# Order and engines of the dense front part, and the activation tables, in a one-core decoder layer

**Profile.** The page is one execution under the profiler, slowest core; times in us unless marked ns, Lnnn a source line. Parts: engine busy times, 40 slices in busy tenths (PEclk is TensorE's granted clock), DMA queues, the critical chain, the costliest instruction groups (busy, mean ns, idle before and its releaser), DMA issues.

```text
span 1907.2 us, 24704 instructions
## 1 busy us (share of the span) xinstructions
PE 1721.4 (90%) x7558; PEld 1356.4 (71%) x7558; DVE 1522.4 (80%) x1668; ACT 1230.0 (64%) x1533; POOL 386.8 (20%) x324
## 2 busy tenths in 40 slices
PE   6991779998599999999999999999999999999977
PEld 5870458853377777777777777777777777777746
DVE  2599852212699999999999999999999999999943
ACT  3442542211278787787878778777877877787752
POOL 2691224400211111111111111111111111111100
PEclk9995779999699999999999999999999999999999
DMA  7220002084299999993999769399999999999821
GB/s 281 102 89 0 1 1 88 18 304 165 81 353 377 373 360 367 377 362 101 371 372 362 257 229 354 104 371 372 360 368 378 358 363 377 371 358 368 295 66 44
DMA packets 133552, 491.12 MB, mean 258 GB/s; under 512 B 6676, under 2 KB 7316, under 8 KB 133462
## 3 DMA queue, kind: packets, MB, share of 16 engines
q1 hardware_dynamic: 121094, 445.02, 61.3%
q0 software_dynamic: 11856, 43.52, 8.6%
q10 hardware_dynamic: 576, 2.23, 0.4%
HBM read 464.54 MB, written 26.21 MB: 257 GB/s over the span
## 4 chain that ended last, share of the span: by engine, by line
DVE 39%; issue 29%; PE 23%; ACT 4%; ACTq 2%; DMA 1%; DVEq 1%; POOL 0%; SPq 0%; POOLq 0%
PE ps L1316 20%; DVE UTr L1243 17%; DVE R1r L1243 7%; DVE X L1260 3%; DVE X L1256 2%; DVE X L1255 2%; ACT R2r L891 2%; PE ps L1548 2%; DVE X L1265 1%; DVE Xr L1249 1%; PE ps L1573 1%; DVE R L1015 1%; ACTq L883 1%; ACTq L882 1%; DVE mx L1032 1%
## 5 line engine op out<-in xcount | busy, mean ns | idle before, releaser
L1243 DVE TENSOR_TENSOR UTr<-ring,R2r 128x1024 fp32r<-128x1024 f32 x560 | 650.9, 1218 | 69.0 <-ACT R2r L891 68.2
L1316 PE MATMUL ps<-R2r,R4r 128*128 128x512 f32 x1960 | 639.6, 396 | 5.7 <-DVE UTr L1243 5.7
L891 ACT ACTIVATE R2r<-ring 128x1024 fp32r<-128x1024 f32 x560 | 565.4, 1052 | 50.8 <-PE ps L1316 50.8
L1316 PE MATMUL ps<-UTr,R4r 128*128 128x512 f32 x1120 | 438.2, 391 | 0.0
L1316 PEld LDWEIGHTS ps<-R2r,R4r 128*128 128x128 f32 x1960 | 366.5, 188 | 91.4 <-DVE Xr L1249 11.2
L1316 PE MATMUL ps<-R1r,R4r 128*128 128x512 f32 x1400 | 386.4, 390 | 0.0
L1243 DVE TENSOR_TENSOR R1r<-ring,R1r 128x1024 fp32r<-128x1024 f32 x280 | 329.6, 1217 | 0.4
L1316 PEld LDWEIGHTS ps<-R1r,R4r 128*128 128x128 f32 x1400 | 262.8, 188 | 55.4
L891 ACT ACTIVATE R1r<-ring 128x1024 fp32r<-128x1024 f32 x280 | 283.1, 1047 | 10.8 <-PE ps L1316 10.7
L1316 PEld LDWEIGHTS ps<-UTr,R4r 128*128 128x128 f32 x1120 | 210.8, 188 | 45.3
L627 POOL CAST sel_c<-sel_tab 128x128 fp32r x35 | 88.3, 2524 | 620.9 <-PE ps L1316 620.9
(11 more groups left out here) (238 smaller groups left out, 1742.8 us busy)
## 6 DMA issues: line engine op xcount, KB each, us to landing
ring<-in_w_gate_up SPq DMA_DIRECT2D x128, 2048.0 KB, 11.2
ring<-in_w_down SPq DMA_DIRECT2D x64, 2048.0 KB, 9.8
ring<-in_w_in SPq DMA_DIRECT2D x9, 2048.0 KB, 9.6
ring<-in_w_o SPq DMA_DIRECT2D x2, 2048.0 KB, 8.5
ring<-in_w_ple_gate SPq DMA_DIRECT2D x2, 2048.0 KB, 13.5
X<-in_x SPq DMA_DIRECT2D x4, 512.0 KB, 6.8
ring<-in_w_attn_out SPq DMA_DIRECT2D x1, 2048.0 KB, 7.7
ring<-in_w_conv_out SPq DMA_DIRECT2D x1, 2048.0 KB, 7.7
```

What stands on the lines that cost most here:

```text
L891: nc.scalar.activation(w_hi[p % NB], raw_piece(p), ACT.Copy).then_inc(hi_ready, 1)
L1243: nc.vector.tensor_tensor(w_lo[p % NB], raw_piece(p), w_hi[p % NB].bitcast(F32), ALU.subtract).then_inc(lo_ready, 1)
L1316: return nc.tensor.matmul(o, a, b, start=start, stop=stop, **kw)
```

**Old kernel.**

- time, median of 3 runs: 1912.39 us (1911.38 to 1913.59)
- the profiled execution: time, span: 1909.04 us, 1907.2 us
- busy in the span: PE, DVE, ACT, POOL: 1721.4, 1522.4, 1230.0, 386.8 us
- one expert block, 887.17 to 924.24 us: PE, DVE, ACT busy: 37.07 us: 35.92, 35.22, 29.01 us
- 150 to 200 us: PE, DVE busy, PE clock: 14.30, 48.89 us, 0.54
- 200 to 250 us: PE, DVE busy, PE clock: 35.38, 31.32 us, 0.77
- second by-channels piece, matmuls from 31.52 us; third from 36.96 us: 24 each
- the gate and branch stretch in the chain of waits: PE from 272.07 us, 122.75 us

**Computes.**

```python
u = rms_norm(h, g_mix)
q, k, v, c_in, gate_a, gate_b = split(u @ w_in)      # u is 512 x 1024, w_in 1024 x 4608
a = diff_attention(q, k, v, ...) @ w_attn_out        # 4 heads of 2 x 64, causal, minus lambda * second softmax
b = conformer_conv(c_in, ...) @ w_conv_out           # GLU, 31-tap depthwise conv, LayerNorm, silu
h = h + (sigmoid(gate_a) * a + sigmoid(gate_b) * b) @ w_o
h = h + moe(rms_norm(h, g_ffn), ...)                 # top 4 of 32 experts, 1024 -> 2 x 1024 -> 1024
h = h + (p @ w_ple) * sigmoid(rms_norm(h, g_ple) @ w_ple_gate)
return rms_norm(h, g_final)
```

**Patch.** Each gate tile becomes a piece of its own: twelve are multiplied ahead of the attention, two in thirds between its steps, two behind it. ScalarE copies their sums to two ring slots (`g_keep`) and applies the sigmoid later. GpSimd's residuals and the convolution's taps all go to VectorE in one written-out order: from piece 10 to 27, one residual and seven taps in turn. The convolution's LayerNorm and silu move ahead of the attention. Ring slots and loads are reordered for it. Every table of ScalarE is loaded by a written instruction, and the dummy activations, that in the expert loop among them, are gone.

```diff
--- before.py
+++ after.py
@@ -72,12 +72,12 @@
-             ("ga0", cols(w_in_v, 5)), ("gb0", cols(w_in_v, 7)), ("ao", w_ao_v), ("co", w_co_v),
-             ("ga1", cols(w_in_v, 6)), ("gb1", cols(w_in_v, 8)),
+             ("ga0", cols(w_in_v, 5)), ("gb0", cols(w_in_v, 7)),
+             ("ga1", cols(w_in_v, 6)), ("gb1", cols(w_in_v, 8)), ("ao", w_ao_v), ("co", w_co_v),
              ("wo0", cols(w_o_v, 0)), ("wo1", cols(w_o_v, 1))]
     at = {name: i for i, (name, _) in enumerate(dense)}
 
-    slots = [0, 1, 2, 3, 0, 1, 2, 3, 0, 1, 2, 1, 2]
+    slots = [0, 1, 2, 3, 0, 1, 0, 1, 0, 1, 0, 4, 2]
     uses = [slots.count(s) for s in range(SLOTS)]
 
     def turn(name):
@@ -87,8 +87,12 @@
 
 
     pieces = [(name, c) for name in ("conv_a", "conv_g", "q", "k", "v") for c in range(4)]
-    for k in range(KD):
-        pieces += [(f"ga{k // 4}", k % 4), (f"gb{k // 4}", k % 4), ("ao co", k)]
+    NG = 2 * KD
+    pieces += [(name, c) for name in ("ga0", "gb0", "ga1", "gb1") for c in range(4)]
+    pieces += [("ao co", k) for k in range(KD)]
+
+
+    GA, GZ = 12, 14
...
+        g_keep = [ring[:, s, :].rearrange("p (c k s) -> p c k s", c=2, k=4) for s in (2, 3)]
...
+        def gate_bank(g):
+
+            return 3 if GA <= g < GZ else 4 + g % 2
...
+                if name == "wo0":
+
+                    sp.wait_ge(gate_mm, NG)
+                if name == "wo1":
+
+                    sp.wait_ge(o_turned, H)
+                    sp.dma_start(x_sb[:, 0:2, :], x_t[:, 0:2, :]).then_inc(x_again[0], 16)
+                    sp.wait_ge(m_ready, KD // 2)
...
-            def tap(j):
-
-                pool.wait_ge(tap_product, j + 1)
-                if j >= 2:
-                    pool.wait_ge(pool_tap, j - 1)
-                nc.gpsimd.tensor_tensor(conv[:, CT - 1, :], conv[:, CT - 1, :], sg[:, j % 4, :], ALU.add)\
-                    .then_inc(pool_tap, 1)
-
-
-            for n_piece in range(len(pieces)):
-                pool.wait_ge(d_hi_ready, n_piece + 1)
-                for w, to, k in piece(n_piece):
-                    last = nc.gpsimd.tensor_tensor(flat(d_lo[n_piece % 2][:, to], k), w,
-                                                   flat(d_hi[n_piece % 2][:, to], k).bitcast(F32), ALU.subtract)
-                last.then_inc(d_lo_ready, 1)
-
-                if 10 <= n_piece < 20:
-                    for j in tap_batch(n_piece):
-                        tap(j)
...
-            link(nc.scalar.activation(gs[:, 0:1], epsc[:, 0:1], ACT.Sqrt))
+            nc.scalar.preload_act_table(ACT.Sqrt)
...
-            def product(j):
-                if j >= 5:
-
-                    act.wait_ge(pool_tap, j - 4)
-                nc.scalar.activation(sg[:, j % 4, :], z[:, CT - 1, j:j + S], ACT.Copy,
-                                     scale=cvec[:, CT - 1, j:j + 1]).then_inc(tap_product, 1)
...
+            def keep_gate(g):
+
+                act.wait_ge(gate_mm, g + 1)
+                q, c = g // 4, g % 4
+                nc.scalar.activation(g_keep[q // 2][:, q % 2, c, :], ps[:, gate_bank(g), :], ACT.Copy)\
+                    .then_inc(gate_out, 1)
+                d_hi_out(22 + g)
+
+            for g in range(GA):
+                keep_gate(g)
+                if g == GA - 3:
+                    act.wait_ge(conv_c, CT)
+                    for t in range(CT):
+                        nc.scalar.activation(sg[:, t, :], conv[:, t, :], ACT.Square).then_inc(conv_sq, 1)
+                if g == GA - 2:
+                    act.wait_ge(conv_var, 1)
+                    nc.scalar.activation(ex[:, 0, 0, :], ps[:, 3, :], ACT.Sqrt, bias=epsc[:, 0:1], scale=1.0 / CW)\
+                        .then_inc(conv_sd, 1)
+                    nc.scalar.preload_act_table(ACT.Sigmoid)
+            for t in range(CT):
+                act.wait_ge(conv_n, t + 1)
+
+                nc.scalar.activation(sg[:, t, :], conv[:, t, :], ACT.Sigmoid,
+                                     bias=cvec[:, t, TAPS + 2:TAPS + 3],
+                                     scale=cvec[:, t, TAPS + 1:TAPS + 2])
+                nc.scalar.activation(conv[:, t, :], conv[:, t, :], ACT.Identity,
+                                     bias=cvec[:, t, TAPS + 2:TAPS + 3],
+                                     scale=cvec[:, t, TAPS + 1:TAPS + 2]).then_inc(conv_ready, 1)
+            nc.scalar.preload_act_table(ACT.Exp)
+            for t in range(CT):
+                act.wait_ge(conv_out, t + 1)
+                nc.scalar.activation(conv_hi[:, t, :], conv[:, t, :], ACT.Copy).then_inc(conv_hi_ready, 1)
...
+                if i % 6 == 4 and GA + i // 6 < GZ:
+                    keep_gate(GA + i // 6)
+                if i == NI - 1:
+                    nc.scalar.preload_act_table(ACT.Sqrt)
...
+            nc.scalar.preload_act_table(ACT.Sigmoid)
+            for g in range(GZ, NG):
+                keep_gate(g)
...
+            for half in range(2):
                 for c in range(2):
-                    nc.scalar.activation(ex[:, k % 2, c, :], ps[:, b + c, :], ACT.Sigmoid)\
-                        .then_inc(gates_sig, 1)
-                if k < KD - 1:
-                    d_hi_out(23 + 3 * k)
-                    d_hi_out(24 + 3 * k)
-
+                    act.wait_ge(gate_out, 8 * half + 4 * c + 4)
+                    part = g_keep[half][:, c, :, :]
+                    nc.scalar.activation(part, part, ACT.Sigmoid).then_inc(gates_sig, 1)
+            for k in range(2, KD):
+                d_hi_out(20 + NG + k)
...
-                    nc.scalar.activation(gs[:, 1:2], epsc[:, 0:1], ACT.Sigmoid)
                     hi(0, 1, 2, 3, 4, 5)
                     results_out(b)
-                    hi(6, 7, 8, 9, 10, 11, 12, 13)
+                    hi(6, 7, 8, 9)
+                    hi(10, 11, 12, 13)
...
+            def lo_piece(n):
+                dve.wait_ge(d_hi_ready, n + 1)
+                for w, to, k in piece(n):
+                    last = nc.vector.tensor_tensor(flat(d_lo[n % 2][:, to], k), w,
+                                                   flat(d_hi[n % 2][:, to], k).bitcast(F32), ALU.subtract)
+                last.then_inc(d_lo_ready, 1)
+
+            def z_gate(t):
+                dve.wait_ge(proj_out, CT + t + 1)
+                nc.vector.tensor_tensor(z[:, t, PAD:PAD + S], z[:, t, PAD:PAD + S], sg[:, t, :], ALU.mult)\
+                    .then_inc(z_ready, 1)
+
+            def taps(first, end):
+
+                for i in range(first, min(end, TAPS * CT)):
+                    j, t = i // CT, i % CT
+                    if j == 0:
+                        dve.wait_ge(z_ready, t + 1)
+                        nc.vector.tensor_scalar(conv[:, t, :], z[:, t, 0:S], cvec[:, t, 0:1],
+                                                cvec[:, t, TAPS:TAPS + 1], ALU.mult, ALU.add).then_inc(conv_tap, 1)
+                    else:
+                        dve.wait_ge(conv_tap, (j - 1) * CT + t + 1)
+                        nc.vector.scalar_tensor_tensor(conv[:, t, :], z[:, t, j:j + S], cvec[:, t, j:j + 1],
+                                                       conv[:, t, :], ALU.mult, ALU.add).then_inc(conv_tap, 1)
+
+            for n_piece in range(6):
+                lo_piece(n_piece)
             dve.wait_ge(setup_tr, 1)
             nc.vector.tensor_copy(cvec[:, :, :], ps[:, 4, 0:CT * (TAPS + 3)].rearrange("p (t j) -> p t j", t=CT))\
                 .then_inc(setup_out, 1)
@@ -998,24 +1006,37 @@
             dve.wait_ge(small_in, SMALL)
             link(nc.vector.tensor_tensor(lprod, lamb[:, 0:4:2, :], lamb[:, 1:4:2, :], ALU.mult))
             nc.vector.tensor_reduce(lam2[:, :], lprod, AX_X, ALU.add).then_inc(lam_dot, 1)
+            dve.wait_ge(setup_out, 1)
 
             for t in range(CT):
-                dve.wait_ge(proj_out, CT + t + 1)
-                nc.vector.tensor_tensor(z[:, t, PAD:PAD + S], z[:, t, PAD:PAD + S], sg[:, t, :], ALU.mult)\
-                    .then_inc(z_ready, 1)
-            dve.wait_ge(setup_out, 1)
-            for t in range(CT - 1):
-                dve.wait_ge(z_ready, t + 1)
-                nc.vector.tensor_scalar(conv[:, t, :], z[:, t, 0:S], cvec[:, t, 0:1],
-                                        cvec[:, t, TAPS:TAPS + 1], ALU.mult, ALU.add).then_inc(conv_tap, 1)
-            with dve.Fori(1, TAPS) as j:
-                for t in range(CT - 1):
-
-                    dve.wait_ge(conv_tap, j * (CT - 1) + (t + 2 - CT))
-                    nc.vector.scalar_tensor_tensor(conv[:, t, :], z[:, t, bass.ds(j, S)],
-                                                   cvec[:, t, bass.ds(j, 1)], conv[:, t, :],
-                                                   ALU.mult, ALU.add).then_inc(conv_tap, 1)
-            dve.wait_ge(conv_tap, TAPS * (CT - 1))
+                lo_piece(6 + t)
+                z_gate(t)
+            for n_piece in range(10, 28):
+                lo_piece(n_piece)
+                taps(7 * (n_piece - 10), 7 * (n_piece - 9))
+
+            lo_piece(28)
+            lo_piece(29)
```

(179 more changed lines are left out.)

17 lines of the change are left out of this document (removed).

**Effect.** New time over old: 0.9734, so faster.

The changed kernel took 1860.15 us (median of 4, 1860.0 to 1861.24) against 1911.89 us before (median of 4): a ratio of 0.9734 (95% interval 0.9722 to 0.9747), 51.7 us less. Forecast were 1829 us.

The account below looks back on a forecast made before the run. TensorE was taken to bound the expert block at 35.9 us, VectorE to pace 18 front pieces. Front part 45, expert loop 35 and outside table loads 3 sum to 83 us: 1912 to 1829 us, range 1806 to 1855.

Parts of the forecast that it names:

- The front part with its hole filled by gates: Ahead of W_o: gates fill TensorE's 36 us standstill before the attention; stretch ends at about 352 us, 45 us less.
- VectorE's pace: Front part: seven taps and a residual take 5.9 us against TensorE's 5.45, setting the pace of 18 pieces, costing 9 us.
- The table load in the expert loop: 35 expert blocks: without Sigmoid load and dummy (1.4 us), a block falls from 37.07 to about 36.05 us, 35 us altogether.
- Table loads outside the loop: ScalarE's table loads outside the expert loop: the change gives some 3 us.

**Why the prediction was right and wrong.**

The direction was right; the size, 83 us forecast and 52 measured, was wrong, and nearly all of the miss is one step: 35 us forecast from taking a table load out of the expert loop, 2 us measured there.

The main cause of the measured gain is that the gate tiles fill the time in which TensorE used to stand still ahead of the attention. In the profile before, it waited 36.0 us there for VectorE's taps; after, 8.8 us. The front part ended at 348.6 us instead of 397.1, 48.5 us less, and the rest of the kernel gave 0.8 us of that back in the profiled executions. With only the twelve gate tiles moved back behind the attention, and every other part of the change kept, the kernel took 1910.0 us, as before the change (1912.17 on the same chip); at most 5.9 of those 49.9 us are a weight load that this rearrangement leaves uncovered. The gates' place was needed for the gain, but not shown to be enough: the gates moved early with the old split of work between VectorE and GpSimd, in its old loop, wasn't tried.

- **The front part with its hole filled by gates, 45 us forecast: right.** It was 48.5 us. Attention's first maxima were forecast near 230 us and came at 223.9; W_o was forecast at 352 us and came at 348.6. The parts in between were each within 6 us of the forecast. The wait that the gates fill gave 27.2 us; the waits between the attention steps, 8.4 us less where two gates lie in them, and a higher mean clock (0.94 of full speed instead of 0.89, some 3.7 us) are among the rest.
- **VectorE's pace: right in itself, its cost too high.** Forecast were 5.9 us for a residual and seven taps without GpSimd, from the 4.7 us that seven taps took once GpSimd had stopped; measured were 5.77. The 9 us that this was to cost TensorE were fewer: the projections with the twelve gates ended at 211.9 us, 4 us ahead of the forecast. The forecast had no term for GpSimd's residuals left beside taps without gaps: with only the residuals back on GpSimd the kernel took 1937.7 us, slower than before the change, since one of its subtractions lasted 78.6 us, beside 116 taps. The Trainium skill says in "SBUF — State Buffer", section "Who interferes with whom", that a VectorE instruction with two SBUF inputs contends with a GpSimd instruction that reads SBUF, and in its section "SBUF: two separate sides" that whichever of the two starts first has the shared ports for the whole instruction, while the other fully blocks. The trace agrees that the two contend, and shows that GpSimd's wait can last over a whole row of VectorE instructions (78.6 us) and not only over the one in flight (0.66 us).
- **The table load in the expert loop, 35 us forecast: wrong, the failed step.** It was read from two true rows, VectorE's 2.0 us wait for ScalarE's first rounded piece behind the load, and TensorE's 1.2 us wait for VectorE's SwiGLU, and from the thought that the first made the second, so that a block without the load would fall from 37.07 to 36.05 us. The block went from 37.06 to 37.00 us; 34 of them gave 2.0 us. With the load and the dummy put back alone the kernel took 1861.3 us against 1860.15, a difference within the spread of the runs, and its blocks took 36.98 us, though ScalarE started 1.3 us later in each. The forecast followed one path through the block and took the rest as free. Two paths lead from the row transposes to the second SwiGLU, and they are equal to within 0.1 us. One goes through the load, ScalarE's first rounding and then along VectorE; in the kernel before it is on the chain of waits in 31 of 35 blocks. On the other, TensorE works off 78 matmuls (17.9 us) and so frees a weight buffer, ScalarE rounds into it (1.07 us), and VectorE takes the residual and runs through the first SwiGLU, a row of residuals and the second SwiGLU, for which TensorE waits. Taking the load out shortens only the first, so TensorE's wait only went from 1.2 to 1.1 us a block. The second path closes on itself from block to block, a ring of dependencies, and beside it lies another of the same length, on to the residual of the SwiGLU's result: with the second SwiGLU moved ahead of one residual, the kernel took 1861.65 us, as this other ring took over; with the residual of its result moved ahead of two more as well, 1816.4 us and 35.71 us a block, on TensorE alone. So with the load gone some 44 us more were to be had in the loop, by the order of VectorE's work.
- **What the load would cost in that shorter block** wasn't tried. VectorE is busy for 35.2 of 36 us in it, so a delay of 1.3 us may well count there; that is argued only.
- **Table loads outside the loop, 3 us forecast: not borne out.** The changed kernel makes 13 of them, the kernel before 10. From W_o through the loop's first pass 2.2 us were won, whose cause is open, and behind the loop 5.0 lost: 1.3 by a load that is new on the chain there, and 3.3 by matmuls in a stretch where the mean granted clock was 0.79 of full speed instead of 0.94. Whether the load brought the lower clock is open. The Trainium skill ("ScalarE: Activation LUTs", section "What ACT_TABLE_LOAD costs") gives about 1283 ns for a load and 2.66 us, with the drain, for a switch to a different set. The traces show 1283 ns as well; the load put back into the loop, of the set that is in use there already, delayed ScalarE by 1.3 us with its dummy, so nothing of the drain's size shows there.

**What to carry to other kernels.**

Before summing up what a wait costs, follow the wait of the engine that bounds the stretch back around one whole period, and look for the path that takes over when this one is cut. A step on the chain of waits is worth only its lead over the next path: the table load was on the chain in 31 of 35 blocks and worth nothing that could be measured. The same holds for rings: moving one step alone gained nothing (1861.65 us), two together 44 us.

Work without dependencies is best put where TensorE stands still for another engine; without that, the rest of this change took 1910.0 us, next to nothing less than before. When two engines contend, a row of instructions written out with no gaps can shut the other out for all its length. Here both kinds of work went to one engine, which avoided it.

**What the runs showed of the hardware.**

GpSimd's subtraction of 128x1024 from SBUF didn't share time with VectorE's back-to-back taps of two SBUF inputs: one that takes 2.40 us otherwise took 78.58 us, and the taps kept their 0.66 us. In the kernel before, where VectorE's taps came from a loop with register work between them, the two got on side by side: there 34 taps from 76 to 140 us had a mean of 1980 ns, and GpSimd's subtractions went on at 2.84 us each. That the register work made the difference wasn't tried by itself.

Loads reached 380 GB/s at a DMA share of 1.02 in the fastest kernel (36 us, with TensorE busy for 35.95 of them, VectorE for 35.22 and ScalarE for 28.25), and TensorE's chain showed no wait for them.
